# State input by quarters, projections dealt unevenly, and a reordered end of the state-space stage

### Which function is being tuned?

```python
cond = silu(c)
ada = cond @ ada_w + ada_b                        # six vectors of 1024: shifts, scales, gates
h = rms_norm(x, mix_pre_g) * (1 + sc_m) + sh_m
u_s, q, k, v, g_s, g_a = split(h @ w_in)          # u_s, q, k, v are 512 wide each
# state-space layer: 32 groups x 64 complex states, 16 channels per group
bu = einsum('gpc,bsgc->bsgp', b_bar, u)
states = scan(s_t = lam_bar * s_{t-1} + bu_t)     # along the 256 tokens
y = einsum('gcp,bsgp->bsgc', c_mat, states).real + d_skip * u
y = gelu(y)
y_s = y * sigmoid(y @ w_glu)
q, k = rope(q), rope(k)                           # then attention, merge, experts, block two
```

### What was edited?

The input `u` is computed in four parts instead of two: one and a half before the first tile, the rest inside tiles 0 and 1. Each part is copied out by ScalarE. The 48 projection products and 16 conditioning steps are dealt by two lists; no step is left for tiles 14 and 15. The angles of the third quarter are made after tile 1, those of the fourth after tile 4, in a room of their own. ScalarE takes the projection copies of the second token half from VectorE. The last conditioning rows are made before tile 14, and the last four wide rows stand before the last output products instead of behind them. The order of loads changes by one place. Some semaphores are merged, and the scratch for dynamic DMA is set to 1024.

```diff
-    for what in ("q0 q1 s0 s1 s2 s3 s4 s5 q2 s6 s7 t1 q3 s8 s9 q4 s10 ...
+    for what in ("q0 q1 s0 s1 s2 s3 s4 s5 q2 s6 q3 s7 t1 s8 s9 q4 s10 ...
...
+def project_copy(k, act, base, dsts, j, banks):
+    s = k["sig"]
+    u = base + 2 * j + 1
+    act.wait_ge(s["proj_ready"], u + 1)
+    d = dsts[j][:, 1, :]
+    act.activation(d, k["ps"][banks[u % len(banks)]][:, 0:d.shape[1]], ACT.Copy).then_inc(s["proj_dve"], 1)
...
+def u_tensor(k, pe, f, part=range(KT)):
+    b, ff = f % 2, f // 2
+    if f == 0:
+        pe.wait_ge(k["landed"][it.slot], it.landed)
+    if f == 2 and 0 in part:
+        pe.wait_ge(s["u_copied"], 1)
+    if f == 3 and 0 in part:
+        pe.wait_ge(s["proj_act"], 1)
+    for kt in part:
+        at = kt * SSM_W + f * P
+        mm = pe.matmul(k["ps"][b][:, ff * S:(ff + 1) * S], ...)
...
+def u_read(k, act, f):
+    act.wait_ge(s["u_ready"] if b == 0 else s["proj_ready"], ff + 1)
+    act.activation(k["uT"][:, f, :], k["ps"][b][:, ff * S:(ff + 1) * S], ACT.Copy).then_inc(done, 1)
...
+SSM_PROJECTS = (0, 0, 5, 4, 4, 7, 3, 3, 3, 3, 3, 3, 3, 3, 2, 2)
+SSM_STEPS = (0, 0, 1, 1, 1, 1, 2, 1, 2, 1, 2, 1, 2, 1, 0, 0)
...
+    u_tensor(k, pe, 0)
+    u_tensor(k, pe, 1, range(KT // 2))
     inputs(0)
     for j in range(SSM_TILES):
         if j + 1 < SSM_TILES:
             inputs(j + 1)
-        for m in range(3 * j, 3 * j + 3):
-            project(m)
+        if j == 0:
+            u_tensor(k, pe, 1, range(KT // 2, KT))
+            u_tensor(k, pe, 2)
+        elif j == 1:
+            u_tensor(k, pe, 3)
+        else:
+            for _ in range(SSM_PROJECTS[j]):
+                project(next(products))
         if j >= SSM_Q and j % SSM_Q == 0:
             outputs(j // SSM_Q - 1)
-        if 10 <= j < 14:
-            ada_wide_tensor(k, pe, j - 10)
-        ada_step_tensor(k, pe, j)
-    outputs(SSM_TILES // SSM_Q - 1)
+        if 11 <= j < 15:
+            ada_wide_tensor(k, pe, j - 11)
+        for _ in range(SSM_STEPS[j]):
+            ada_step_tensor(k, pe, next(steps))
     for i in range(4, 8):
         ada_wide_tensor(k, pe, i)
+    outputs(SSM_TILES // SSM_Q - 1)
...
 VectorE's order:
-            ssm_angles(f, dve, 2)
-            dve.tensor_copy(f["uT"][:, 2:4, :]..., k["ps"][1][:, :])
-            ssm_vector(f, dve, range(0, 3))
+            ssm_vector(f, dve, range(0, 2))
+            ssm_angles(f, dve, 2)
+            ssm_vector(f, dve, range(2, 5))
             ssm_angles(f, dve, 3)
-            ssm_vector(f, dve, range(3, 6))
-            project_read(f, dve, 1, 2, qkv_dst, (0,), (2, 3))
-            ssm_vector(f, dve, range(6, 9))
+            ssm_vector(f, dve, range(5, 10))
             ada_vector(f, dve, 1)
-            ssm_vector(f, dve, range(9, 11))
-            project_read(f, dve, 1, 2, qkv_dst, (1,), (2, 3))
-            ssm_vector(f, dve, range(11, 16))
+            ssm_vector(f, dve, range(10, 14))
+            ada_vector(f, dve, 2)
+            ssm_vector(f, dve, range(14, 16))
             ssm_skip(f, dve, 3)
-            ada_vector(f, dve, 2)
-            project_read(f, dve, 1, 2, qkv_dst, (2,), (2, 3))
```

More of the change, by code:

```diff
@@ L127 @@
  post_square post_mean post_root
- router_pe router_dve router_exp y_init y_kept tie_loaded bias_loaded
- moe_bias moe_tail0 moe_tail1
+ router_pe router_dve router_exp y_init y_kept bias_loaded
+ moe_bias u_ready u_copied
  moe_ones moe_weighed moe_xe moe_xe_read moe_wT moe_wT_read moe_gu moe_gate moe_sig moe_step moe_act moe_hid moe_hid_read moe_down moe_y moe_share moe_added moe_done
@@ L134 @@
  gate_in gate_sig cmp_blk cmp_h cmp_sig cmp_hid cmp_kv cmp_k cmp_kT cmp_kT_read cmp_score cmp_arg cmp_exp cmp_p cmp_pT
- out_ready final_loaded stored""".split()
+ out_ready late_loaded stored""".split()
 ROUTER_PE = {n: i + 1 for i, n in enumerate(["folded 0", "folded 1", "router_ready", "places_ready 1", "places_ready 2", "order_sum", "weights_T", "sorted_sum"])}
@@ L227, in ada_tail @@
         part(f"tail{g}", ("ada", 3 * g + 2), 2 * ADA_GROUP, 2 * 512, 0, (9 * g - 1) % 3, (sig["ada_rows"], g + 1))
-    for what in ("q0 q1 s0 s1 s2 s3 s4 s5 q2 s6 s7 t1 q3 s8 s9 q4 s10 s11 s12 s13 q5 s14 s15 t2").split():
+    for what in ("q0 q1 s0 s1 s2 s3 s4 s5 q2 s6 q3 s7 t1 s8 s9 q4 s10 s11 s12 s13 q5 s14 s15 t2").split():
         {"q": qkv, "s": ada_step, "t": ada_tail}[what[0]](int(what[1:]))
@@ L338, in ada_step_tensor @@
     bank = k["ps"][g]
+    if kt == 0:
+        pe.wait_ge(*((s["u_copied"], 2) if g == 0 else (s["proj_dve"], 1)))
     pe.wait_ge(it.sem, it.landed)
@@ L745, in in_first_tensor @@
     term("hT_lo", in_high)
-def u_tensor(k, pe):
+def u_tensor(k, pe, f, part=range(KT)):
     s = k["sig"]
     it = k["plan"]["w_u"]
[L751 to L758, removed]
+    b, ff = f % 2, f // 2
[7 more added lines that the diff above has]
+        at = kt * SSM_W + f * P
+        mm = pe.matmul(k["ps"][b][:, ff * S:(ff + 1) * S], k["ring"][it.slot][:, at:at + P], k["hT"][:, kt, :], start=kt == 0, stop=kt == KT - 1)
+    if KT - 1 in part:
+        mm.then_inc(*((s["u_ready"], 1) if b == 0 else (s["proj_ready"], 1)))
+def u_read(k, act, f):
+    s = k["sig"]
+    b, ff = f % 2, f // 2
+    act.wait_ge(s["u_ready"] if b == 0 else s["proj_ready"], ff + 1)
+    done = s["u_copied"] if b == 0 else (s["proj_act"], s["proj_dve"])[ff]
+    act.activation(k["uT"][:, f, :], k["ps"][b][:, ff * S:(ff + 1) * S], ACT.Copy).then_inc(done, 1)
 def rope_rotate(eng, steps, dst, src, nh, half, cos, sin, tmp):
@@ L882, in ssm_angles @@
     a, b = angles_of(k, q)
-    if q == 2:
-        dve.wait_ge(s["trig_done"], 2)
+    if q == 3:
+        dve.wait_ge(s["trig_done"], 6)
     def state(i, jj):
@@ L909, in angles_of @@
         scratch = k["rows"][:, 0:2 * D]
-    elif q == 3:
-        scratch = k["ring"][2][:, 4096:6144]
+    elif q >= 2:
+        scratch = k["angle_room"][:, :]
     else:
@@ L941, in ssm_vector @@
         if jj == 0:
-            dve.wait_ge(s["trig_done"], 6 if q == 0 else 8)
+            dve.wait_ge(s["trig_done"], 2 * q + 2)
         cosb = spread(k["table"][:, q, 0, jj, :], 2)
@@ L976, in ssm_skip @@
                              in1=k["ps"][6 + q % 2][:, 0:S], op0=ALU.mult, op1=ALU.add).then_inc(s["gelu_in"], 1)
+SSM_PROJECTS = (0, 0, 5, 4, 4, 7, 3, 3, 3, 3, 3, 3, 3, 3, 2, 2)
+SSM_STEPS = (0, 0, 1, 1, 1, 1, 2, 1, 2, 1, 2, 1, 2, 1, 0, 0)
+assert sum(SSM_PROJECTS) == 6 * KT and sum(SSM_STEPS) == 2 * KT
 def ssm_tensor(k, pe):
@@ L981, in ssm_tensor @@
     it = k["plan"]["ssm_b"]
-    pe.wait_ge(k["landed"][it.slot], it.landed)
-    pe.wait_ge(s["proj_act"], 1)
-    pe.wait_ge(s["proj_dve"], 1)
     def inputs(j):
+        if j % SSM_Q == 0:
+            f = j // SSM_Q
+            pe.wait_ge(*((s["u_copied"], f // 2 + 1) if f % 2 == 0 else (s["proj_act"] if f == 1 else s["proj_dve"], 1)))
         if j >= 2:
@@ L1021, in project @@
             pe.drain().then_inc(s["qkv_half"], 1)
+    u_tensor(k, pe, 0)
+    u_tensor(k, pe, 1, range(KT // 2))
+    pe.wait_ge(k["landed"][it.slot], it.landed)
     inputs(0)
+    steps, products = iter(range(2 * KT)), iter(range(6 * KT))
     for j in range(SSM_TILES):
@@ L1843, in bias_tensor @@
     s = k["sig"]
-    pe.wait_ge(s["tie_loaded"], 16)
+    pe.wait_ge(s["late_loaded"], 16)
     for t in range(TT):
@@ L2111, in down @@
             if halves and f == 0:
-                for c in range(2):
-                    pe.wait_ge(s[f"moe_tail{c}"], 16)
+                pe.wait_ge(s["late_loaded"], 48)
             if halves and f == 2:
@@ L2374, in moe_sync @@
                 for c, m in enumerate(MOE_TAIL):
-                    landed = k["moe_landed"][m % MOE_RING] if lo else s[f"moe_tail{c}"]
+                    landed = k["moe_landed"][m % MOE_RING] if lo else s["late_loaded"]
                     sp.dma_start(k["pieces"][m % MOE_RING][:, lo:lo + half], k["src"]["moe"][bass.ds(MOE_PIECES * e[p] + 4 + c, 1), :, lo:lo + half].rearrange("o p n -> (o p) n")).then_inc(landed, 16)
@@ L2649, in final_vector @@
     s, vs = k["sig"], k["vs"]
-    dve.wait_ge(s["final_loaded"], 16)
+    dve.wait_ge(s["late_loaded"], 64)
     def gained(u):
@@ L3359, in program @@
         ring = [place(ctx, f"slot{i}", [P, SLOT]) for i in range(3)]
+        place(ctx, "angle_room", [P, 2 * D])
         place(ctx, "x", [P, TT, D])
@@ L3581, in _ @@
             moe_ahead(f, sp, 3)
-            sp.dma_start(f["b_down"][0:E, :], src["b_down"]).then_inc(s["tie_loaded"], 16)
+            sp.dma_start(f["b_down"][0:E, :], src["b_down"]).then_inc(s["late_loaded"], 16)
             sweeps_sync(f, sp)
@@ L3585, in _ @@
             sp.wait_ge(s["out_ready"], 12)
-            sp.dma_start(k["final_row"][:, :], src["final_norm"]).then_inc(s["final_loaded"], 16)
+            sp.dma_start(k["final_row"][:, :], src["final_norm"]).then_inc(s["late_loaded"], 16)
             for t in range(TT):
@@ L3607, in _ @@
             ssm_trig_scalar(f, act, 1)
-            act.wait_ge(s["proj_ready"], 1)
```

(15 more changed lines are left out.)

### Where does the old version spend its time?

One profiled execution on the slowest core, in us unless ns is written; L12 is line 12 of the kernel. 1 busy time (PEld: TensorE's weight loads), 2 busy tenths in 40 slices (PEclk: granted clock), 3 DMA queues, 4 the chain that ended last, 5 costly groups with the idle time before them and its releaser, 6 DMA issues.

```text
span 2349.5 us, 26822 instructions
## 1 busy us (share of the span) xinstructions
PE 2185.5 (93%) x10922; PEld 1309.4 (56%) x10922; DVE 1001.8 (43%) x1733; ACT 636.8 (27%) x1024; POOL 25.4 (1%) x38
## 2 busy tenths in 40 slices
PE   5989988998899899989887999989999999999998
PEld 3447752333333333323324888668887886557887
DVE  6971142222222222212215555755556553375555
ACT  3021110011001011001104433654435442065433
POOL 0000000000000000000000000100000000100000
PEclk9999989999999999999988999989999999989999
DMA  7771469999999999999997543324544443312541
GB/s 310 263 284 70 151 267 409 427 423 428 427 421 429 427 428 421 428 428 425 422 427 319 215 162 142 144 100 182 203 168 189 180 188 121 143 55 108 215 166 76
DMA packets 43215, 633.67 MB, mean 270 GB/s; under 512 B 5072, under 2 KB 5072, under 8 KB 6256
## 3 DMA queue, kind: packets, MB, share of 16 engines
q1 hardware_dynamic: 43088, 631.90, 65.6%
HBM read 630.84 MB, written 1.05 MB: 269 GB/s over the span
## 4 chain that ended last, share of the span: by engine, by line
PE 71%; DMA 17%; DVE 4%; ACT 3%; issue 2%; SPq 0%; DVEq 0%; ACTq 0%
DMA piece<-in_moe 17%; PE bank L2081 12%; PE bank L1976 10%; PE bank L1978 10%; PE bank L1977 10%; PE bank L2123 6%; PE bank L643 3%; PE bank L1350 2%; PE bank L2062 2%; PE bank L2147 2%; PE bank L1017 1%; PE bank L1387 1%; PE bank L1354 1%; PE bank L1164 1%; PE bank L2421 1%
## 5 line engine op out<-in xcount | busy, mean ns | idle before, releaser
L2081 PE MATMUL bank<-piece,xeT 128*64 128x512 f32 (+1 forms) x2304 | 452.7, 629 | 58.9 <-DMA piece<-in_moe 52.5
L1982 DVE TENSOR_TENSOR ffn_lo<-slot,ffn_hi 128x2048 fp32r<-128x2048 f32 x132 | 302.1, 2292 | 153.0 <-ACT ffn_hi L2582 147.5
L2081 PEld LDWEIGHTS bank<-piece,xeT 128*64 128x64 f32 (+1 forms) x2304 | 136.4, 132 | 342.5 <-issue 320.0
L2582 ACT ACTIVATE ffn_hi<-slot 128x2048 fp32r<-128x2048 f32 x132 | 251.8, 1913 | 126.2 <-PE bank L1978 115.9
L1976 PE MATMUL bank<-ffn_hi,hT_hi 128*128 128x512 f32 x672 | 265.4, 395 | 2.8 <-DVE ffn_lo L1982 2.8
L1978 PE MATMUL bank<-ffn_hi,hT_lo 128*128 128x512 f32 x672 | 262.0, 390 | 0.0
L1977 PE MATMUL bank<-ffn_lo,hT_hi 128*128 128x512 f32 x672 | 261.4, 389 | 0.0
L2196 DVE TENSOR_TENSOR hT<-hT,bank 128x512 f32<-128x512 f32 x144 | 92.2, 682 | 264.3 <-PE bank L2147 264.2
L2244 DVE TENSOR_SCALAR work<-bank 128x256 f32<-128x256 f32 x60 | 25.5, 425 | 348.6 <-PE bank L2088 348.6
L1976 PEld LDWEIGHTS bank<-ffn_hi,hT_hi 128*128 128x128 f32 x672 | 126.2, 188 | 28.6 <-issue 3.6
L1978 PEld LDWEIGHTS bank<-ffn_hi,hT_lo 128*128 128x128 f32 x672 | 126.1, 188 | 26.9
(11 more groups left out here) (672 smaller groups left out, 2635.7 us busy)
## 6 DMA issues: line engine op xcount, KB each, us to landing
piece<-in_moe SPq DMA_DIRECT2D x190, 2048.0 KB, 23.7
slot<-in_ffn SPq DMA_DIRECT2D x44, 3072.0 KB, 10.3
slot<-in_ada SPq DMA_DIRECT2D x16, 1024.0 KB, 5.7
slot<-in_merge SPq DMA_DIRECT2D x4, 3072.0 KB, 11.8
slot<-in_nsa_in SPq DMA_DIRECT2D x5, 2048.0 KB, 7.4
slot<-in_ada SPq DMA_DIRECT2D x2, 3072.0 KB, 18.3
slot<-in_w_in SPq DMA_DIRECT2D x6, 1024.0 KB, 7.2
slot<-in_hy_in SPq DMA_DIRECT2D x3, 2048.0 KB, 7.8
```

The costliest lines, as they stand in the source:

```text
L1982: return dve.tensor_tensor(lo, x, hi.bitcast(F32), ALU.subtract)
L2081: pe.matmul(bank[n * c:n * (c + 1), :], x[:, kt, :], w[i][:, at:at + 512], start=kt == 0, stop=False)
L2582: act.activation(k["ffn_hi"][:, ffn_room(m, piece), :], k["ring"][it.slot][:, piece * PIECE:(piece + 1) * PIECE], ACT.Copy).then_inc(s["ff ...
```

### How long did it take before?

| | before |
|---|---|
| median of 3 runs | 2348.04 us (2340.35 to 2355.75) |
| profiled execution | 2351.32 us, span 2349.5 us |
| TensorE busy | 2185.5 us, 93% |
| VectorE busy | 1001.8 us, 43% |
| ScalarE busy | 636.8 us, 27% |
| mean granted TensorE clock | 0.969 |
| stretch 100 to 140 us | TensorE 39.58, VectorE 37.79 us busy |
| stretch 140 to 180 us | TensorE 32.32, VectorE 26.87 us busy |

### Did it help?

The edit hardly moved the run time (+0.36%).

| | before | after |
|---|---|---|
| median of 17 runs each | 2348.39 us (2340.35 to 2355.75) | 2357.57 us (2351.08 to 2362.33) |
| ratio to before, 95% interval | 1 | 1.0036 (1.0027 to 1.0046) |
| span of the profiled execution | 2349.5 us | 2356.6 us |
| last conditioning step ends | 148.71 | 148.12 |
| VectorE's tile 15 ends | 148.03 | 160.21 |

The change made the kernel slower by 0.36%, 8.5 us with an interval of 6 to 11 (0.0027 and 0.0046 of 2348); the two medians lie 9.18 us apart. In the two profiled executions attention starts 6.77 us later, the output projection of the mixer also 6.77 us later, and the span is 7.1 us longer: the loss is complete before attention, and what follows passes it on.

A forecast was written before the change was run, and what follows sets the result against it. It took VectorE, nearly always busy, and the serial tail to bound the stage, with TensorE limiting the head. Tail about 7 us and head 0 to 3 summed to 6 to 9 less, likeliest 7: 2341 us, range 2332 to 2350.

The forecast's parts named there:

- with the conditioning steps ended two tiles sooner, both the row arithmetic and the wide rows fit beside the last two tiles: End of the state-space stage: skip, GELU and gate product follow the output products instead of 8.3 us of waiting.
- About 7 us less: Serial work behind VectorE's last tile, before attention: called the sure gain, about 7 us less.
- 0 to 3 us for the head: Start of the state-space stage: tile 0 starts sooner, but moved angles and remaining input limit the gain to 0 to 3 us.
- The way to a slower time: Single in-order load queue: projection quarters wait behind conditioning loads, three waits of about 4 us, giving 2353 us; slower by over 1%: 0.01.
- the 48 forecast: Start of tile 0 on VectorE: three eighths of the input, 5.9 us, would let it start near 48 instead of 58.53.
- the rotation ended with the gate product: VectorE before attention: 7.8 us of rotation ends about as late as the gate product, perhaps taking back half a microsecond.
- the outcome given a chance of 0.97: Whole kernel: measured time within 1% of before, chance 0.97; faster by over 1% was given 0.02.

### Why was the prediction wrong?

**The main cause.** The new head with its uneven deal of TensorE's work cost the time, and the new end gained nothing to set against it. With the new head and the old end the kernel took 2356.28 us, 0.33% more than before, and attention began 5.04 us later. With the old head and the new end it took 2349.21 us, 0.03% more and within the noise, and attention began 1.69 us later. Together these are the 0.36% and, but for 0.04 us, the 6.77 us of the change.

The new head brought TensorE late. It entered the tiles 9.3 us sooner than before, but began the input of tile 14 8.3 us later (the changed kernel, then before):

```profile
142.56 1.13 PE L1020 MATMUL bank<-uT,slot 128*128 128x256 f32 x4
```

```profile
134.24 1.13 PE L991 MATMUL bank<-uT,slot 128*128 128x256 f32 x4
```

With the new head and the old end VectorE waited 12.4 us in the tiles for such inputs, where it had waited 1.4, and tile 15 ended at 155.09 instead of 148.03. Three moves that take no work away, an earlier load, two earlier copies and the middle conditioning rows one tile earlier, brought the input of tile 14 in the changed kernel to 135.88, the last conditioning step from 148.12 to 141.43, attention to 167.19 and the kernel to 2347.00 us, against 2347.76 us of the kernel before on the same chip. With them the loss is gone. What went with them is TensorE's stop of 4.83 us in tile 5, where it stood for a load and for copies, and the lower clock behind it; the waits for conditioning loads, 2.1 us, stayed. The three were not tried with the old end, so how much of the 5.04 us they give back there is not shown.

The order of the new end decided what the lateness cost. VectorE makes the last conditioning rows ahead of its last two tiles, and they need TensorE's last conditioning step; those two tiles, the last output products and the rotation then come behind it. Moving the rows one tile later, and nothing else, brought attention from 173.91 to 169.41 and the kernel to 2350.51 us; putting back the whole old end brought it only to 172.18. The step itself ended no later than before, 148.12 against 148.71 us, with 25.79 us instead of 18.43 from it to attention. That looks as if the order were the whole loss, but with the old end the step ended at 148.74 and there were still 23.44 us behind it.

**The step that failed: "with the conditioning steps ended two tiles sooner, both the row arithmetic and the wide rows fit beside the last two tiles".** The wide rows did. The row arithmetic did not. The steps ended two tiles sooner by number, not in time. TensorE makes the input of tile 14 before it does the step that it deals to tile 13, so VectorE reaches the place of the rows while TensorE still has that step ahead. With the changed kernel VectorE stood there for 7.82 us. With the old head and only the new end it stood for 6.00 us, and the kernel took 2349.21 us, no faster than before: the end, counted as 7 us of gain, put attention 1.69 us later. The rows of before would have shown it: its step of tile 13 ran at 139.07, and VectorE had ended tile 13 at 137.52:

```profile
136.83 0.69 DVE L963 TENSOR_TENSOR ssm_r<-work,table 128x512 f32<-128x512 f32 x1
...
139.07 1.06 PE L342 MATMUL bank<-slot,cond 128*32 128x512 f32 x8
```

That alone is a wait of 2.6 us (140.13 less 137.52), and two more steps had to be fitted in ahead of it.

**"About 7 us less" in the tail.** In the changed kernel the tail behind tile 15 did get shorter: from 19.1 us (148.03 to 167.14) to 13.7 (160.21 to 173.91). That is 5.4, not 7. The output products took 3.65 us instead of 1.77, at a granted clock of 0.54, after TensorE had stood 2.79 us ahead of them. And it was paid for: the tiles ended 12.2 us later.

**"0 to 3 us for the head" less.** Wrong in sign, and the second step that failed. The new head and deal with the old end took 2356.28 us, and attention began 5.04 us later than before. Neither engine kept its start. Of the 9.4 us by which VectorE's tile 0 began sooner, 7.2 went to the angles of the third quarter, which it now makes behind tile 1:

```profile
58.92 1.14 DVE L916 TENSOR_SCALAR angle_room<-consts,ssm_small 128x256 f32<-128x256 f32 x4
...
66.11 0.68 DVE L972 TENSOR_TENSOR work<-bank,table 128x512 f32<-128x512 f32 x1
```

TensorE entered the tiles 9.3 us sooner (48.00 against 57.32), but the rest of the input, 5.34 and 3.62 us, stood inside them. Both were named in the prediction; what its sum left out is that TensorE then stopped. In tile 5 it stood for 4.83 us and ran the next eight instructions in 6.03 us at a granted clock of 0.60; where that stop was removed, eight took 3.67. The prediction named TensorE as the limit and did not follow it. It called TensorE hardly less busy than VectorE; in the stretch from 100 to 140 us of the kernel before, TensorE was the busier one, 39.6 against 37.8 of 40 us, and neither had room to take over the other's time.

**The way to a slower time: right in kind, short in size.** A projection quarter did wait behind a conditioning load whose room a later step frees: its load was issued at 82.75 us instead of 72.89 (the changed kernel, then before):

```profile
82.75 0.43 SPq L3600 DMA_DIRECT2D slot<-in_w_in  x1
```

```profile
72.89 0.43 SPq L3560 DMA_DIRECT2D slot<-in_w_in  x1
```

With two copies by ScalarE, which held TensorE at the same place, moved ahead, TensorE still stood for the load until 88.63. Removing both waits moved the last step by only 1.9 us, because loads, most of them issued only when VectorE's middle conditioning rows had freed their room, then held TensorE for 5.0 us (0.66, 3.06 and 1.27). The end named for this way was 2353 us, which is 2341 and three waits of 4 us, so it still held the 7 us of the tail; these did not come, and the change took 2357.57.

**What held.** Tile 0 started at 49.13 us, near the 48 forecast, and the rotation ended with the gate product, at 172.30 and 172.29. Nothing behind the stage changed: the shift of 6.77 us at attention is still 6.77 us at the output projection, and 7.1 us in the span. The time lies above the range, which ended at 2350, but within 1% of before, the outcome given a chance of 0.97.

### What carries over to other kernels?

When work is moved to an earlier tile, ask when its last producer ends in microseconds, on that engine's own order, and add up everything that now stands behind that moment; the tile's number says little when one engine runs a tile ahead of the other. If two engines are both nearly full, starting them sooner may gain nothing unless the loads and the copies between them come sooner as well: here 9 us of earlier start ended as a loss until a load, two copies and a set of rows were moved up. Try each end of a two-ended change by itself: here the end alone was worth nothing and the head alone cost 5 us.

### What did the runs show of the hardware?

A short stop of TensorE can cost more than its own length. In the changed kernel, after 4.83 us of standing the granted clock was 0.60 in the stretch behind it; after 2.79 us it was 0.54, and the same 32 instructions took about twice as long. The stretches of after (us, then busy us and count for TensorE, its weight loads, VectorE, ScalarE and GpSimd, granted clock, DMA share, GB/s), and the stretch of one of the runs without the stop:

```profile
90.80:96.70 5.90, 5.90 (x8) 2.33 (x8) 5.60 (x11) 2.02 (x3) 0.00 (x0) 0.60 0.00 0
160.30:164.00 3.70, 3.60 (x32) 1.69 (x32) 0.00 (x0) 0.00 (x0) 0.00 (x0) 0.54 0.00 0
```

```profile
157.60:159.50 1.90, 1.86 (x32) 0.86 (x32) 0.00 (x0) 0.60 (x1) 0.00 (x0) 1.00 0.96 414
```

The last line is the kernel with the rows one tile later: there the output products followed the wide rows without a pause and took 1.91 us at a granted clock of 1.00. The two clocks of these stretches are mixes of 1.2 and 2.4 GHz, mostly the lower. The Trainium skill, "TensorE: Matmul & The Clock Gate", section "What's actually happening", gives these two levels, the lower for an engine that was idle; the granted clock of 0.54 behind a wait and of 1.00 without one agrees with it. Not every wait brought the lower clock: with the new head and the old end TensorE stood 2.78 us ahead of the last wide rows, which then took 3.86 us at a granted clock of 1.00, while in the kernel before they took 5.55 us at 0.69 behind the same 2.78 us. Why the two differ stays open.
